# Projecting the values in fp32 from unsplit weight chunks

**Profile.** How to read it: one execution, slowest core, us unless ns; L and a number is a source line. 1 busy time by engine, 2 the same in 40 slices (tenths; PEclk the granted TensorE clock), 3 DMA queues, 4 the chain that set the end, 5 groups by cost and what they waited for, 6 DMA issues and landing times.

```text
span 757.7 us, 9985 instructions; the slowest of 8 cores (749.3 to 757.7 us)
## 1 busy us (share of the span) xinstructions
PE 720.2 (95%) x3749; PEld 491.3 (65%) x3749; DVE 618.6 (82%) x726; ACT 497.7 (66%) x609; POOL 23.5 (3%) x32
## 2 busy tenths in 40 slices
PE   4999999999999998999999999999999997989895
PEld 4986878887788895555555555555555554555452
DVE  4798987766969578989888989888989877777895
ACT  5777453444544357888777778777777666576775
POOL 1103100100100000000000000000000000000000
PEclk9999999999999999999999999999999999999998
DMA  8989654748993799999999999999999999999971
GB/s 222 345 279 291 231 180 179 244 154 283 310 312 131 259 260 287 328 342 344 344 332 340 348 343 344 332 342 340 343 343 331 339 343 333 342 345 342 338 232 32
DMA packets 36473, 221.77 MB, mean 293 GB/s; under 512 B 3912, under 2 KB 4182, under 8 KB 12230
## 3 DMA queue, kind: packets, MB, share of 16 engines
q1 hardware_dynamic: 34186, 212.79, 84.1%
q0 software_dynamic: 2240, 8.35, 3.4%
HBM read 219.65 MB, written 1.47 MB: 292 GB/s over the span
## 4 chain that ended last, share of the span: by engine, by line
PE 63%; DMA 24%; DVE 9%; ACT 2%; issue 1%; SPq 0%; ACTq 0%; DVEq 0%
PE banks L536 13%; PE banks L537 13%; PE banks L538 13%; DMA raw<-in_weights 10%; PE banks L552 9%; DMA raw_probs<-in_weights 5%; DMA raw_late<-in_weights 5%; DMA raw_own<-in_weights 4%; DVE w_low L423 4%; PE banks L593 3%; PE banks L746 2%; PE banks L722 2%; PE banks L724 1%; PE banks L723 1%; PE banks L575 1%
## 5 line engine op out<-in xcount | busy, mean ns | idle before, releaser
L536 PE MATMUL banks<-w_high,activations 128*66 128x512 f32 x592 | 234.4, 396 | 13.1 <-DVE w_low L423 12.8
L537 PE MATMUL banks<-w_low,activations 128*66 128x512 f32 x592 | 232.7, 393 | 0.0
L538 PE MATMUL banks<-w_high,activations 128*66 128x512 f32 x592 | 232.3, 392 | 0.0
L423 DVE TENSOR_TENSOR w_low<-raw,w_high 128x1024 fp32r<-128x1024 f32 x115 | 135.6, 1219 | 29.6 <-ACT w_high L942 29.3
L942 ACT ACTIVATE w_high<-raw 128x1024 fp32r<-128x1024 f32 x115 | 117.0, 1053 | 36.1 <-PE banks L552 17.7
L536 PEld LDWEIGHTS banks<-w_high,activations 128*66 128x66 f32 x592 | 80.7, 136 | 73.9 <-DVE w_low L423 13.6
L538 PEld LDWEIGHTS banks<-w_high,activations 128*66 128x66 f32 x592 | 80.8, 136 | 56.4
L423 DVE TENSOR_TENSOR w_low<-raw_late,w_high 128x1024 fp32r<-128x1024 f32 x88 | 103.3, 1218 | 14.0 <-ACT w_high L942 14.0
L537 PEld LDWEIGHTS banks<-w_low,activations 128*66 128x66 f32 x592 | 80.8, 136 | 52.3
L942 ACT ACTIVATE w_high<-raw_late 128x1024 fp32r<-128x1024 f32 x88 | 89.7, 1053 | 19.4 <-DMA raw_late<-in_weights 12.2
L423 DVE TENSOR_TENSOR w_low<-raw_own,w_high 128x1024 fp32r<-128x1024 f32 x44 | 51.2, 1218 | 5.8 <-ACT w_high L942 5.8
(11 more groups left out here) (245 smaller groups left out, 1020.0 us busy)
## 6 DMA issues: line engine op xcount, KB each, us to landing
raw<-in_weights SPq DMA_DIRECT2D x57, 1024.0 KB, 16.3
raw_late<-in_weights SPq DMA_DIRECT2D x44, 1024.0 KB, 25.8
raw_own<-in_weights SPq DMA_DIRECT2D x22, 1024.0 KB, 26.1
raw_probs<-in_weights SPq DMA_DIRECT2D x22, 1024.0 KB, 28.5
wide<-in_weights SPq DMA_DIRECT2D x16, 1024.0 KB, 20.5
qu_rows<-in_weights SPq DMA_DIRECT2D x13, 1024.0 KB, 22.6
queries<-in_weights SPq DMA_DIRECT2D x9, 1024.0 KB, 20.4
raw_x_high<-in_weights SPq DMA_DIRECT2D x7, 1024.0 KB, 13.2
```

Of the source, the lines that this page charges most:

```text
L423: eng.tensor_tensor(wls[s][:, q], raws[raw_slot(RAW_OF["w", c])][:, q], whs[s][:, q].bitcast(F32), ALU.subtract).then_inc(S["w_low"], 1)
L536: nc.tensor.matmul(out, hi, wh, start=first, stop=False)
L537: nc.tensor.matmul(out, hi, wl, start=False, stop=False)
L538: return nc.tensor.matmul(out, lo, wh, start=False, stop=last)
```

**Timings so far.**

- time, median of 3 runs: 772.75 us
- profiled execution, span of the slowest core: 757.7 us (cores 749.3 to 757.7)
- TensorE matmul busy: 720.2 us (95%)
- VectorE busy: 618.6 us (82%)
- ScalarE busy: 497.7 us (66%)
- weights queue (q1): 212.79 MB, 84.1% of 16 engines' span
- granted TensorE clock, mean of the dies: 0.996 and 0.997

**Task.**

```python
xn = rmsnorm(h, g_mix)
q, k, v, u = split(xn @ w_in)                      # v: 8 heads of 128
w = softmax(q0 k0) - lam * softmax(q1 k1)          # causal, per head
o = rmsnorm(w @ v, g_sub) * (1 - lam_init)
h = h + concat(o, pool_mixer(u)) @ w_out
gate, up = split(rmsnorm(h, g_ffn) @ w_gate_up)    # d_ff 5632
h = h + (silu(gate) * up) @ w_down
h = h + sigmoid(rmsnorm(h, g_ple) @ w_ple_gate) * (p @ w_ple_proj)
```

**Patch.** The eight value chunks are not split. TensorE reads the raw fp32 chunk as the stationary operand and does one fp32 matmul of 132 columns (66 own, 66 mixed) where there were two fp32r ones. The own rows are summed into one fp32 tile, the mixed and kept sums are copied once instead of being split (mixed by ScalarE, kept by VectorE). Four of the value chunks are loaded into the room of the two split pairs, which the values no longer need; one further slot is opened beside the own rows. The order of loads, the points at which slots open and the order of VectorE's column sums (`x_whole`) change with it.

```diff
+CHUNK_ORDER = [*range(2, VP0 + 2), VP0 + 6, VP0 + 7, *range(VP0 + 2, VP0 + 6), *range(WA0, CHUNKS)]
-RAW_ALL = 21
+RAW_ALL = 26
+PAIR_SLOTS = {21: 30, 22: 30, 23: 31, 24: 31}
+EXTRA_SLOT = 25
-FIRST_LOADS = {28: 9, 29: 14, VP0 + 4: SCORE_SLOT, VP0 + 5: 10, VP0 + 9: 3, VP0 + 10: 4, VP0 + 12: 16, VP0 + 14: 7, VP0 + 15: 8,
-               VP0 + 16: 17, VP0 + 18: 5, VP0 + 19: 6, VP0 + 21: 11, VP0 + 23: 12, VP0 + 25: 13}
+FIRST_LOADS = {28: 9, 29: 14, VP0 + 2: 21, VP0 + 3: 22, VP0 + 4: 23, VP0 + 5: 24, WA0: SCORE_SLOT, WA0 + 1: 10, WA0 + 2: EXTRA_SLOT,
+               WA0 + 4: 3, WA0 + 5: 4, WA0 + 6: 16, WA0 + 7: 1, GU0: 17, GU0 + 1: 9, GU0 + 2: 7, GU0 + 3: 8, GU0 + 4: 13,
+               GU0 + 5: 5, GU0 + 6: 6, GU0 + 8: 11, GU0 + 10: 14, GU0 + 11: 2, GU0 + 12: 12}
-TURNED_READ = {5: KD, 6: KD}
-MIXED_READ = {11: VP0 + 4, 12: VP0 + 5, 13: VP0 + 6}
+TURNED_READ = {5: KD, 6: KD, 13: 12}
+MIXED_READ = {11: VP0 + 5, 12: VP0 + 7}
...
 def project_values(g):
...
                     if g < KD:
-                        pe.wait_ge(S["xw_low"], 2 * g + 1)
+                        pe.wait_ge(S["mixed_taken"], g + 1)
+                    if j == 0:
+                        pe.wait_ge(raw_landed[raw_slot(r)], 16 * RAW_TURN[r])
                     for i in range(4):
-                        if j == 0 and i % 2 == 0:
-                            low_wait(pe, c, i // 2)
-                        at = slice(i * Q4 + j * P, i * Q4 + (j + 1) * P)
-                        wh, wl = whs[slot][:, at], wls[slot][:, at]
-                        both = (both_moving if g < KD else both_kept)(dt, i)
-                        nc.tensor.matmul(ps[:, i, 0:4 * R], wh, both, start=dt == 0, stop=False)
-                        ins = nc.tensor.matmul(ps[:, i, 0:4 * R].rearrange("p (a l n) -> p a l n", a=2, l=2)[:, :, 0, :],
-                                               wl, both[:, :, 0, :], start=False, stop=dt == KD - 1)
+                        at = i * Q4 + j * P
+                        ins = nc.tensor.matmul(ps[:, i, 0:2 * R], raws[raw_slot(r)][:, at:at + P],
+                                               (both_moving if g < KD else both_kept)(dt, i), start=dt == 0, stop=dt == KD - 1)
...
 # ScalarE and VectorE skip the value chunks when they split
-                        high_half(*divmod(done[0], 2))
+                        if not is_value(done[0] // 2):
+                            high_half(*divmod(done[0], 2))
...
-                    nc.scalar.activation(mixed_part(dt, 0), mixed_sum(dt, 0), ACT.Copy).then_inc(S["xw_high"], 1)
-                    nc.scalar.activation(kept_part(dt, 0), mixed_sum(dt, 1), ACT.Copy).then_inc(S["xw_high"], 1)
+                    nc.scalar.activation(mixed_part(dt), mixed_sum(dt, 0), ACT.Copy).then_inc(S["mixed_taken"], 1)
...
-                    dve.wait_ge(S["xw_high"], 2 * dt + 2)
-                    tt(mixed_part(dt, 1), mixed_sum(dt, 0), mixed_part(dt, 0).bitcast(F32), ALU.subtract).then_inc(S["xw_low"], 1)
-                    tt(kept_part(dt, 1), mixed_sum(dt, 1), kept_part(dt, 0).bitcast(F32), ALU.subtract).then_inc(S["xw_low"], 1)
+                    dve.wait_ge(S["mixed_taken"], dt + 1)
+                    nc.vector.tensor_copy(kept_part(dt), mixed_sum(dt, 1)).then_inc(S["kept_taken"], 1)
...
-                    if g + 4 < KD:
-                        x_whole(g + 4)
...
+                    for n in (2 * g + 3, 2 * g + 4):
+                        if n < KD:
+                            x_whole(n)
...
 # sync queue, before a load
+                    elif slot in PAIR_SLOTS:
+                        chunk_used(sync, PAIR_SLOTS[slot])
+                    elif before is not None and is_value(STREAM[before][1]) and STREAM[before][0] == "w":
+                        chunk_used(sync, STREAM[before][1])
...
+                    elif slot == EXTRA_SLOT:
+                        chunk_used(sync, AT["u", 7])
+                        sync.wait_ge(S["scores"], NH)
+                        sync.wait_ge(S["new_ready"], 1)
+                        sync.wait_ge(S["out_done"], 16 * 4)
```

More of the change, by code:

```diff
@@ L63 @@
 OWN_IN = 3
-MIX0 = 5 * 512 + 256 + XR
-XO = MIX0 + 2 * 8 * R
+MIX = 2 * 8 * R
+XO = MIX + 5 * 512 + 256 + XR
+OWN_SUMS = MIX
+EXTRA = OWN_SUMS + KD * R
 PIECES = KD // 4
-LEAD = XO + 2 * XP + 2 * T - 4 * CH
+GAP = 8
+KEYS0 = XO + 6
+PAGES0 = EXTRA + CH
+LEAD = PAGES0 + AW - 2 * CH
 Q0 = 2
@@ L95, with is_value, splits_until @@
 CHUNKS = PG0 + 16
+def is_value(c):
+    return VP0 <= c < WA0
+def splits_until(c):
+    return c if c < VP0 else c - NH
 def source(c):
@@ L106, in source @@
     return {"key": i if i < 2 else 8 + i, "q": Q0 + i, "u": U_CHUNKS[0] + i, "wo": VT0 + NH + i}[kind]
-STREAM = [("x", 0), ("w", 0), ("x", 1), ("w", 1), ("x", 2), ("x", 3)] + [("w", c) for c in range(2, CHUNKS)]
+CHUNK_ORDER = [*range(2, VP0 + 2), VP0 + 6, VP0 + 7, *range(VP0 + 2, VP0 + 6), *range(WA0, CHUNKS)]
+STREAM = [("x", 0), ("w", 0), ("x", 1), ("w", 1), ("x", 2), ("x", 3)] + [("w", c) for c in CHUNK_ORDER]
 def value_chunk(g):
     return VP0 + g // 4
-RAW_ALL = 21
+RAW_ALL = 26
 BEGIN_SLOTS = (0, 1, 2, 14, 18, 19, 15)
 SCORE_SLOT = 20
-FIRST_LOADS = {28: 9, 29: 14, VP0 + 4: SCORE_SLOT, VP0 + 5: 10, VP0 + 9: 3, VP0 + 10: 4, VP0 + 12: 16, VP0 + 14: 7, VP0 + 15: 8,
-               VP0 + 16: 17, VP0 + 18: 5, VP0 + 19: 6, VP0 + 21: 11, VP0 + 23: 12, VP0 + 25: 13}
-LAST_LOADS = {10: DN0 + 30, 11: GU0 + 9, 12: GU0 + 33, 13: GU0 + 65, SCORE_SLOT: GU0 + 9}
+PAIR_SLOTS = {21: 30, 22: 30, 23: 31, 24: 31}
[3 more added lines that the diff above has]
+               GU0 + 5: 5, GU0 + 6: 6, GU0 + 8: 11, GU0 + 10: 14, GU0 + 11: 2, GU0 + 12: 12}
+LAST_LOADS = {10: DN0 + 30, 11: GU0 + 9, 12: GU0 + 33, 13: GU0 + 65, SCORE_SLOT: GU0 + 9, EXTRA_SLOT: WA0 + 2}
 SUMMED_READ = {3: 4, 4: 8, 16: 12, 17: KD}
-TURNED_READ = {5: KD, 6: KD}
-MIXED_READ = {11: VP0 + 4, 12: VP0 + 5, 13: VP0 + 6}
+TURNED_READ = {5: KD, 6: KD, 13: 12}
+MIXED_READ = {11: VP0 + 5, 12: VP0 + 7}
 EARLY_LOADS = {15: 12, 9: 13}
@@ L138, in raw_slots @@
         slots.append(turns.pop(0))
-        turns.append(slots[-1])
+        if not is_value(c):
+            turns.append(slots[-1])
     return slots
@@ L162, in split_slot @@
     return c % 2 if c < SPLIT_SWITCH else (2, 1, 0)[(c - SPLIT_SWITCH) % 3]
-SPLIT_BEFORE = [next((b for b in range(c - 1, -1, -1) if split_slot(b) == split_slot(c)), None) for c in range(CHUNKS)]
+SPLIT_BEFORE = [next((b for b in range(c - 1, -1, -1) if split_slot(b) == split_slot(c) and not is_value(b)), None)
+                for c in range(CHUNKS)]
 C_ID, C_ONE, C_SEL, C_EPS, C_IOTA = 0, 128, 256, 384, 385
@@ L263, in layer @@
         raw_a = [sb(f"raw{i}", [P, XP]) for i in range(3)]
+        with ExitStack() as front:
+            raw_pairs = sb("raw_pairs", [P, 4 * CH], where=front)
         wh_a = [sb(f"w_high{i}", [P, CH], F32R) for i in range(2)]
         wl_a = [sb(f"w_low{i}", [P, CH], F32R) for i in range(2)]
-        REACH = 2 * KD * T + 2 * XP + XO
+        REACH = 2 * KD * T + GAP + 2 * XP + XO
         with ExitStack() as front:
             x_own = sb("x_high_own", [P, REACH], F32R, where=front)
-        xh, xo = x_own[:, 0:KD * T], x_own[:, REACH - XO:REACH]
+        MIX_AT = REACH - XO
+        xh, xo = x_own[:, 0:KD * T], x_own[:, MIX_AT:REACH]
+        with ExitStack() as front:
+            streamed = sb("streamed", [P, MIX_AT + EXTRA], where=front)
         with ExitStack() as front:
@@ L272, in layer @@
         with ExitStack() as front:
-            raw_h = sb("raw_x_high", [P, 3 * CH], where=front)
-        acts = sb("activations", [P, KD * T], F32R)
+            raw_h = sb("raw_x_high", [P, KD * T + GAP], where=front)
+        acts = sb("activations", [P, KD * T + GAP], F32R)
         with ExitStack() as front:
@@ L286, in layer @@
         with ExitStack() as front:
[L287 to L290, removed]
             sb("under_p", [P, Q4], where=front)
@@ L293, in layer @@
             pl = sb("p_low_sb", [P, 2, R], F32R, where=front)
-            sb("under_w", [P, LEAD - Q4 - 4 * R - 16], where=front)
+            sb("under_w", [P, LEAD - Q4 - 4 * R - 8], where=front)
             wh_b = sb("w_high2", [P, CH], F32R, where=front)
@@ L297, in layer @@
         raw_d = sb("raw_own", [P, LEAD + 4 * CH])
+        keys = raw_d[:, KEYS0:KEYS0 + 2 * XP]
+        tabs = raw_d[:, KEYS0 + 2 * XP:KEYS0 + 2 * XP + 2 * T]
         wide = sb("wide", [P, CH])
@@ L317, in layer @@
         V = sb("vector_sb", [P, V_ALL])
-        small = sb("small", [P, 160])
-        pages = sb("page_sb", [P, NPG], I32)
-        rows = sb("row_index", [P, NPG], I32)
+        small = V[:, V_LAM:V_LAM + 160]
+        warm_sb = sb("warm_sb", [P, 1])
+        page_ints = sb("page_ints", [P, 2 * NPG], I32)
+        pages, rows = page_ints[:, 0:NPG], page_ints[:, NPG:2 * NPG]
         p_raw = msk[:, 0:2 * R]
@@ L327, in layer @@
             + [raw_d[:, LEAD + i * CH:LEAD + (i + 1) * CH] for i in (3, 2)] + [wide[:, :], qbd[:, :]] \
```

(145 more changed lines are left out.)

20 lines of the change are left out of this document (7 added, 13 removed).

**Effect.** The edit saved 1.2% of the run time.

The changed kernel takes 765.63 us (median of 4 runs, 762.98 to 767.03) against 772.8 us for the kernel before in the same comparison: ratio 0.9883, 95% interval 0.9839 to 0.9927. The forecast was 757 us, range 750 to 765: the gain is 7.2 us where 16 were forecast, and 765.63 us lies 0.6 us above the range, while the ratio applied to the 772.75 us that the forecast starts from gives 763.7 us, inside it.

A forecast was written before the change was run, and what follows sets the result against it. The prediction took the landing of the last weight byte as the bound, with 15 to 17 of 19.5 us of unused value-stage transfer regained: 772.75 - 16 = about 757 us, range 750 to 765.

The forecast's parts named there:

- The end is set by when the last weight byte lands.: 340 to 720 us: DMA never rests at 340 GB/s, TensorE ends at the weights' pace, idle 11.6 of 120 us after 600.
- The change takes away exactly the holders of the sync queue: Value stage, 220 to 270 us: waits on x sums and low parts go; 15 to 17 of 19.5 us unused transfer regained.
- with waits that remain: Value stage: the part of 19.5 us unused transfer not regained, left to mixed sums and pages of the cache.
- TensorE saves 6 to 15 us, one fp32 matmul of 132 columns takes 0.12 to 0.19 us.: Value projection: one fp32 matmul replaces each of 128 pairs that start every 0.24 us.
- keep up: TensorE must match the DMA's gain: its 6 to 15 us saving, with late idle time absorbing what is missing.
- The slower end that the forecast named: Sync queue: one late new condition stops all loads behind it; 20 us more DMA silence gives about 777 us; slower 0.04.
- expose 1 to 3 us of the normalisation: Before the output projection: the shorter second sweep exposes part of the normalisation chain, 1 to 3 us.
- Relief of VectorE: Value stage: the vector engines lose 16 halves of splitting; the sync queue's 54.3 us wait on VectorE's low parts is targeted.
- The earlier summing of the columns: Value stage: columns of x summed sooner free their slots sooner; the sync queue waited 24.6 us on them.

**Why the prediction was right in direction and its gain too large.**

**Main cause of the measured outcome.** The kernel is faster because more weights land before the stretch in which the DMA is full to the end. From 340 to 720 us the 16 DMA engines run at a share of 1.00 and at 336 to 341 GB/s, before and after, so each megabyte fetched earlier is worth about 2.9 us. By 340 us 2.78 MB more have landed (90.33 against 87.55 MB, mean of 8 cores), which is 8.2 us. In the comparison on one chip the kernel gained 9 to 11 us (748.83 against 758 to 760 us), and the mean span of its cores 8.4 to 9.2 us. With the changed computation kept and only the loads held back as if four buffers did not exist, the kernel took 760.5 us and all was lost.

**"The end is set by when the last weight byte lands."** Right, within limits. With 4.2 MB less to load later and every instruction kept, the changed kernel fell by 6.1 us, half of the 12.3 us of transfer; then TensorE had no idle time left. The sustained 340 GB/s is 95% of the 358 GB/s that the Trainium skill (Perfetto Trace Analysis, Engine Utilization) gives as a core's share of the memory bandwidth; the trace agrees.

**"The change takes away exactly the holders of the sync queue", with 15 to 17 us of transfer regained.** Half right, and 8.2 us were regained. In the stretch from 200 to 250 us the DMA share went from 0.80 to 1.00. The waits for VectorE's low parts between 190 and 300 us fell from 54.3 to 29.1 us, those for the summed columns of x only from 24.6 to 21.2. And the loads ran into the next holder: two buffers that open after the last slice of mixed rows, 15.7 us of waiting in one piece, so that 12 of the 40 us of transfer from 250 to 290 us went unused. Of 3.6 MB gained by 250 us 2.8 were left at 340 us. This wait was in view before, with 6.2 us: the forecast left it in a rest of 2.5 to 4.5 us "with waits that remain". The buffers opened at 264.6 us before and at 263.5 us after, so arriving earlier only made the queue wait longer.

**"TensorE saves 6 to 15 us, one fp32 matmul of 132 columns takes 0.12 to 0.19 us."** This is the step that failed, a mis-sized term. The matmul took 0.225 us and the replaced fp32r pair 0.24, so 128 of them saved 1.9 us. The estimate lay between two prices read from the trace before, 0.11 us for 56 columns and 0.3 for 264; but every fp32 matmul is recorded twice (the program has 8 matmuls of 56 columns there and the trace 16 records), so both were prices of half a matmul. The value stage therefore nearly kept its length (205.8 to 285.1 us before, 205.2 to 282.3 us after on the same core), and the buffers that wait for its mixed rows opened about as late as ever. The Trainium skill (FP8 and Floating Point Precision, TensorE Precision Notes) says true fp32 takes four passes through the array; 132 columns four times at the full 2.4 GHz are 0.220 us as an estimate, and the 0.225 us of the trace agree. For 56 columns the same estimate is 0.093 us and the trace shows 0.215, so there the passes do not set the price; what does was not examined.

**What was missing to the 16 us.** That term is enough to account for it: with 56 of the 128 fp32 matmuls taken out (12.6 us of TensorE, inside the forecast's 6 to 15), the buffers behind the mixed rows opened 3 to 6 us earlier, the DMA share in the late part of the stage rose from 0.73 to 0.93, another 3.2 MB landed by 340 us, and the kernel took 741.5 us, 16.7 under the kernel before. How the further gain divides between the bytes and TensorE's own shorter work was not separated. The prediction had held TensorE's saving for something that only had to "keep up"; in truth the stage's length opens buffers, and so it is part of the DMA's gain.

**The feared sides.** The slower end that the forecast named was one late condition that stops every load behind it in the sync queue. Such a wait came, but after the DMA had gained a lead; it cost part of the gain and caused no loss. The shortened second sweep of the projection was to expose 1 to 3 us of the normalisation (named, but not in the sum). The sweep did not shorten noticeably, and TensorE's idle time from 290 to 340 us was 2.6 us before and after (core 2). Relief of VectorE was worth little: with 16 reductions of 1.2 us put in place of its work the kernel took 750.4 us, 1.6 more, though the ratios to the kernel before, taken in two comparisons, put the two kernels about 4 us apart. The earlier summing of the columns alone showed no clear worth (749.78 us with the old order, the mean span of the cores unchanged within 0.2 us): 2.4 MB missing at 250 us were made up by 290 us, out of the transfer time that otherwise went unused. The new order of the chunks and the one further slot were not tested alone.

**What to carry to other kernels.**

In a kernel that streams its weights, count the megabytes landed at the point where the DMA becomes full for good: here that number, and not busy time, priced the change ahead of it, as long as TensorE had idle time left behind it. Bytes won early are kept only if the next holder in the queue opens in time, so follow the waits of the issuing queue one holder further than the one you remove. Before taking the price of an instruction from the trace, compare the number of its records with the number in the program.

**What the runs showed of the hardware.**

An fp32 matmul shows as two records with a weight load each. From 56 to 132 columns its price hardly moves, and at 264 columns it has doubled: 16 records in 1.72 us at 56 columns, 72 in 8.10 us at 132 and 2 in 0.45 us at 264, that is 0.215, 0.225 and 0.45 us for one matmul. An fp32r pair of 264 and 132 columns took 0.24. Replacing two fp32r matmuls by one fp32 matmul of 132 columns thus saved TensorE next to nothing; what it saved was the splitting, on ScalarE and VectorE, and the room of four chunks.
